# A three-stage RMSNorm-transpose prologue, and a later place for the reciprocal broadcasts, in a two-layer decoder trunk

### Which function is being tuned?

```python
def rms_norm(x, g):
    return x * lax.rsqrt(jnp.mean(x * x, axis=-1, keepdims=True) + EPS) * g

for i in range(DEPTH):                       # DEPTH = 2, x: (8, 2048, 1024)
    h = rms_norm(x, pre_norm)
    if i % 2 == 0:
        # 3 groups (window, dilation): (128,1), (512,4), (2048,16); 16 heads of 64
        # o = sum_g softmax_g(lse_g) * o_g ; then (o * silu(z)) @ w_out
        h = dilated_attention_mixer(h, attn_w_in, attn_w_out, rel_bias)
    else:
        h = s5_mixer(h, ...)
    x = x + rms_norm(h, post_norm)
```

### Which lines change?

`make_hT` is cut into three stages, which work on tiles t, t-1 and t-2 in one step, with three buffers each for the input, the scaled tile and the statistics. The squares go to a tile of their own (`jk`) and no longer into `xs`. In `finalize`, eight empty entries are put on the queue between the four `prep` and the four `span` closures; an empty entry uses up one iteration's turn, and costs nothing when the queue is flushed.

```diff
@@ make_hT
+    NS = 3
+    xt = E(nc.sbuf_tensor("xt_" + name, [128, NS, D], F32))
+    xs = E(nc.sbuf_tensor("xs_" + name, [128, NS, D], F32))
+    jk = E(nc.sbuf_tensor("jk_" + name, [128, D], F32))
+    st = E(nc.sbuf_tensor("st_" + name, [128, NS, 4], F32))
...
-    for tt in range(NT):
-        sl = tt % 2
+    def stage1(tt):
+        sl = tt % NS
         B.S.dma("sp", xt[:, sl, :], src[tt * 128:(tt + 1) * 128, :], d_x[sl],
                 [src_res[tt]] if src_res else (), [r_xt[sl]])
-        B.act(xs[:, sl, :], xt[:, sl, :], AF.Square, [r_xt[sl]], [r_xs[sl], r_st[sl]],
-              accum_out=st[:, sl, 0:1])
-        rms_rstd(B, st[:, sl, 0:1], st[:, sl, 1:2], r_st[sl], r_st[sl])
+        B.act(jk[:, :], xt[:, sl, :], AF.Square, [r_xt[sl]], [r_jk, r_st[sl]], accum_out=st[:, sl, 0:1])
+        B.ts("dve", st[:, sl, 1:2], st[:, sl, 0:1], 1.0 / D, ALU.mult, [r_st[sl]], [r_st[sl]],
+             s2=EPS, op1=ALU.add)
+
+    def stage2(tt):
+        sl = tt % NS
+        B.act(st[:, sl, 1:2], st[:, sl, 1:2], AF.Sqrt, [r_st[sl]], [r_st[sl]])
+        B.recip(st[:, sl, 1:2], st[:, sl, 1:2], [r_st[sl]], [r_st[sl]])
         B.ts("dve", xs[:, sl, :], xt[:, sl, :], st[:, sl, 1:2], ALU.mult,
              [r_xt[sl], r_st[sl]], [r_xs[sl]])
+
+    def stage3(tt):
+        sl = tt % NS
         for half in range(2):
             bk = half + 2 * (tt % 2)
...
+    for t in range(NT + 2):
+        if t < NT:
+            stage1(t)
+        if 0 <= t - 1 < NT:
+            stage2(t - 1)
+        if 0 <= t - 2 < NT:
+            stage3(t - 2)
@@ finalize
                 for s in range(4):
                     dq.append(lambda s=s: prep(s))
+                for _ in range(8):
+                    dq.append(None)
                 for s in range(4):
                     dq.append(lambda s=s: span(s))
```

More of the change, by code:

```diff
@@ L398, in make_hT @@
     E = scope
[L399 to L405, removed]
-    for tt in range(NT):
-        sl = tt % 2
+    NS = 3
[3 more added lines that the diff above has]
+    st = E(nc.sbuf_tensor("st_" + name, [128, NS, 4], F32))
+    r_xt = [B.R("xt%d" % i) for i in range(NS)]
+    r_xs = [B.R("xs%d" % i) for i in range(NS)]
+    r_st = [B.R("st%d" % i) for i in range(NS)]
+    r_jk = B.R("jk")
+    d_x = [ctx["new_dsem"]("d_x%s%d" % (name, i)) for i in range(NS)]
+    def stage1(tt):
+        sl = tt % NS
         B.S.dma("sp", xt[:, sl, :], src[tt * 128:(tt + 1) * 128, :], d_x[sl],
                 [src_res[tt]] if src_res else (), [r_xt[sl]])
-        B.act(xs[:, sl, :], xt[:, sl, :], AF.Square, [r_xt[sl]], [r_xs[sl], r_st[sl]],
-              accum_out=st[:, sl, 0:1])
-        rms_rstd(B, st[:, sl, 0:1], st[:, sl, 1:2], r_st[sl], r_st[sl])
+        B.act(jk[:, :], xt[:, sl, :], AF.Square, [r_xt[sl]], [r_jk, r_st[sl]], accum_out=st[:, sl, 0:1])
[5 more added lines that the diff above has]
+        B.recip(st[:, sl, 1:2], st[:, sl, 1:2], [r_st[sl]], [r_st[sl]])
         B.ts("dve", xs[:, sl, :], xt[:, sl, :], st[:, sl, 1:2], ALU.mult,
              [r_xt[sl], r_st[sl]], [r_xs[sl]])
+    def stage3(tt):
+        sl = tt % NS
         for half in range(2):
```

### What did one profiled run look like?

How to read it: one execution, slowest core, us unless ns; L and a number is a source line. 1 busy time by engine, 2 the same in 40 slices (tenths; PEclk the granted TensorE clock), 3 DMA queues, 4 the chain that set the end, 5 groups by cost and what they waited for, 6 DMA issues and landing times.

```text
span 2988.1 us, 34213 instructions; the slowest of 8 cores (2972.7 to 2988.1 us)
## 1 busy us (share of the span) xinstructions
PE 1803.4 (60%) x10032; PEld 933.8 (31%) x10032; DVE 1317.1 (44%) x3149; ACT 914.2 (31%) x1500; POOL 244.0 (8%) x180
## 2 busy tenths in 40 slices
PE   2487778877787877778846208349431404087856
PEld 1233333333333333333412008226211202054322
DVE  4414142342413334142333687532566565634743
ACT  1245455353544545455443100112000101012332
POOL 0100000000000000000013200000000000001425
PEclk9995967768587785958758655569755555568978
DMA  3220201102011110201005200221000000002026
GB/s 93 81 68 1 67 15 43 39 15 60 8 50 32 36 47 8 60 15 43 8 14 179 98 0 1 78 92 29 1 0 1 1 0 1 1 29 87 27 93 196
DMA packets 125046, 128.25 MB, mean 43 GB/s; under 512 B 4160, under 2 KB 110912, under 8 KB 124480
## 3 DMA queue, kind: packets, MB, share of 16 engines
q1 hardware_dynamic: 120256, 109.29, 12.3%
q0 software_dynamic: 4608, 16.78, 1.4%
HBM read 109.28 MB, written 16.78 MB: 42 GB/s over the span
## 4 chain that ended last, share of the span: by engine, by line
PE 49%; DVE 23%; ACT 9%; issue 9%; DMA 5%; POOL 3%; DVEq 1%; ACTq 0%; SPq 0%; POOLq 0%
PE ps L177 40%; PE ps L669 5%; DVE zt L200 4%; DVE Zb L200 4%; ACT OA L195 4%; DVE hT L206 3%; DVE T L200 3%; PE ps L662 3%; PE ps L182 2%; DVE VA L217 1%; POOL yt_t L200 1%; ACT PT L195 1%; DVEq L366 1%; DMA out<-yt_t 1%; DVE RHL L200 1%
## 5 line engine op out<-in xcount | busy, mean ns | idle before, releaser
L177 PE MATMUL ps<-hT,w0s_bf 128*128 128x512 bf16 x2560 | 599.7, 397 | 35.6 <-POOL VA L222 12.7
L177 PEld LDWEIGHTS ps<-hT,w0s_bf 128*128 128x128 bf16 x2560 | 256.0, 101 | 371.0 <-issue 103.9
L200 DVE TENSOR_TENSOR LT<-ps,BT 128x512 f32<-128x512 f32 x384 | 264.0, 691 | 203.7 <-PE ps L177 137.6
L195 ACT ACTIVATE PT<-LT 128x512 bf16<-128x512 f32 x384 | 240.5, 629 | 250.5 <-DVE LT L200 152.2
L177 PE MATMUL ps<-Sb,Cmb 64*128 64x64 bf16 x512 | 97.0, 276 | 356.3 <-DVE Sb L217 356.3
L669 PE MATMUL ps<-PT,VA 128*128 128x32 bf16 (+3 forms) x1536 | 254.1, 286 | 45.2 <-ACT PT L195 32.5
L200 DVE TENSOR_TENSOR RHL<-OA,RHL 1x512 bf16<-1x512 f32 x64 | 43.6, 681 | 432.4 <-ACT RHL L195 432.4
L200 POOL TENSOR_TENSOR GT<-OA,SZ 64x512 bf16<-64x512 f32 x64 | 80.7, 1261 | 1351.5 <-DVE OA L200 1351.5
L177 PE MATMUL ps<-QK 64*128 64x256 bf16 (+1 forms) x768 | 185.1, 343 | 7.2 <-ACT SZ L195 7.2
L177 PE MATMUL ps<-WO,GT 128*128 128x512 bf16 x512 | 123.9, 401 | 93.3 <-ACT WO L195 61.6
L669 PEld LDWEIGHTS ps<-PT,VA 128*128 128x128 bf16 (+1 forms) x1536 | 144.9, 147 | 100.6 <-issue 99.0
(11 more groups left out here) (130 smaller groups left out, 2357.9 us busy)
## 6 DMA issues: line engine op xcount, KB each, us to landing
w0s_st<-w SPq DMA_DIRECT2D x80, 512.0 KB, 3.9
xt_t<-x SPq DMA_DIRECT2D x32, 512.0 KB, 4.3
xt_a<-x SPq DMA_DIRECT2D x16, 512.0 KB, 3.5
x<-yt_t POOLq DMA_DIRECT2D x16, 512.0 KB, 5.0
xt_b<-x SPq DMA_DIRECT2D x16, 512.0 KB, 3.2
out<-yt_t POOLq DMA_DIRECT2D x16, 512.0 KB, 5.0
BT<-bias SPq DMA_DIRECT2D x8, 768.0 KB, 5.4
wo0s_st<-wo SPq DMA_DIRECT2D x4, 1024.0 KB, 8.5
```

The costliest lines, as they stand in the source:

```text
L177: return e.matmul(out, lhsT, rhs, start=start, stop=stop)
L195: return e.activation(out, in_, func, **kw)
L200: return e.tensor_tensor(out, in0, in1, op)
```

### How fast was the old version?

| | before |
|---|---|
| time, median of 2 runs | 3005.36 us (2990.88 to 3019.84) |
| profiled execution: time | 2989.7 us |
| profiled execution: span, slowest core | 2988.1 us (cores 2972.7 to 2988.1) |
| mean granted TensorE clock, cores | 0.712 to 0.715 |
| TensorE matmul busy | 1803.4 us (60%) |
| VectorE busy | 1317.1 us (44%) |
| ScalarE busy | 914.2 us (31%) |
| GpSimd busy | 244.0 us (8%) |

### What was expected?

The prediction took VectorE to set the prologues' pace and TensorE to wait for denominators in each head pair's middle. 2989.7 - 41 (prologues) - 16 (delayed broadcasts) gave about 2932 us, between 2900 and 2968.

### What happened to the run time?

The changed kernel takes 2927.14 us (median of 11 executions) against 2990.35 us (median of 10) for the kernel before, measured beside it on the same chip, about 63 us less. The two profiled executions differ by 65.5 us (2989.7 to 2924.16 us).

A forecast was written before the change was run, and what follows sets the result against it.

The forecast's parts named there:

- the main cause: RMSNorm-transpose prologue ahead of each layer: VectorE sets its pace, and three stages remove its waits of 0.40 and 1.34 us.
- 41 us for the prologues: Both RMSNorm-transpose prologues: about 1.45 us less per tile over some 30 tiles, 43 us, less 2 or 3 for filling.
- 16 us for the later broadcasts: Middle of each head pair: two iterations gained for each of eight pairs, 21 us, of which 16 kept after broadcasts collide.
- about 0.1 us in place of each wait: Prologue tile on VectorE: both waits go except about 0.1 us between instructions each, leaving 4.8 to 5.0 us per tile.
- the filling of the pipeline: Both prologues: filling the three-stage pipeline takes back 2 or 3 us of the 43 us gained.
- The step that failed: Middle of each head pair: eight iterations of delay let two iterations, 1.3 us each, run inside TensorE's 10.43 us gap.
- The feared half clock: Some 130 us of projections: altered rhythm leaves TensorE at half clock, costing 65 us or more, near 3000 us; chance 0.05.

### Why was the prediction right, and which of its terms were not?

The prediction said 2932 us, between 2900 and 2968, and 2927.14 us were measured. The range and the main cause were right. That the total came so close is luck: its two terms, 41 us for the prologues and 16 us for the later broadcasts, were off by 16 and 11 us in opposite directions.

**The main cause was named rightly.** VectorE set the pace of the RMSNorm-transpose prologue, which stands once ahead of each layer, and twice per tile of 128 tokens it stood in its own program order behind a result of another engine: 0.40 us for ScalarE's square root and 1.34 us for TensorE's transposes. Such a wait can be filled with another tile's work only if the program issues that work ahead of the waiting instruction, and three tiles' work in one step does so. With three buffers but the old order a tile kept its 6.39 us and both waits, and the kernel its 2991.99 us; with the new order, and the broadcasts where they were, the kernel took 2936.46 us against 2991.13 us, and the two prologues were 55.5 us shorter in sum. The Trainium skill, "PSUM — Partial Sum Buffer", section "Engine vs sequencer instructions", says that the queues of ScalarE, VectorE and GpSimd are "strict FIFO". The trace agrees: in the old order VectorE stood idle for both waits in every tile that was read. The new prologue is the main cause of the 63 us, as it brings 56.8 us of them.

**The size of that term was too small: 41 us forecast, 56.8 us measured.** The prediction left about 0.1 us in place of each wait, and took 1.45 us off a tile (its own figures, 1.74 less twice 0.1, would give 1.54). In fact a tile fell by 1.92 us, from 6.38 to 4.46 us. The two waits are 0.40 + 1.34 = 1.74 us of it. The other 0.18 us is that at both places the instruction now starts before the recorded end of the one ahead: the evictions out of PSUM start at 42.28 us, the scaling ahead of them (41.62 for 0.75) ends at 42.37, an overlap of 0.09 us in place of a gap, and twice 0.09 is 0.18. With two stages, where only the transposes' wait goes, a tile took 4.95 us, which is 6.38 - 1.34 - 0.09. Fifteen intervals of 1.92 us in each of the two prologues make 57.6 us. So the filling of the pipeline, for which 2 or 3 us had been taken off, costs, by this estimate, under 1 us in both together.

**The term of the delayed broadcasts was too large: 16 us forecast, 4.9 us measured.** In the middle of each head pair TensorE waited some 10 us for the first head's denominators, ahead of the first matmul that broadcasts their reciprocals, and eight empty queue entries put the broadcasts off. The step that failed was that two iterations run inside the gap, and that two iterations of 1.3 us are therefore gained per head pair. The two iterations do run there. But, first, they are iterations of the group in which a step of TensorE takes 0.95 us (239.06 to 240.01 in the changed kernel), not the 1.3 us read a little later in another group. Second, once these two iterations have run early, the broadcasts are the only work that is ready at the end of the gap: with only two empty entries the denominators were ready at 265.58 us and the next exponential at 267.08 us, and with eight entries TensorE has nothing to do for those 1.5 us. Two times 0.95 less 1.5 is 0.4 us per head pair, or 3 us over eight, as an estimate; the eight stretches between the two heads' copies out of PSUM, where the delay acts, became 3.5 us shorter (355.6 to 352.1 us), and the attention part as a whole 4.9 us, or 5.4 us in a run with the delay alone. The broadcasts themselves, about 1 us each, cost the same where they now stand, among iterations in which TensorE is full. The run with two entries instead of eight shows it: it keeps the two iterations in the gap, fills most of the slot, and shortens the eight stretches by 14.2 us and the attention part by 16.4 us (the kernel 2976.94 us against 2991.13 us). So most of the 16 us were to be had, with another length of the delay; two entries together with the new prologue were not run.

**The feared half clock didn't come.** The slower case was that the altered rhythm would leave the projections behind the prologue at 1.2 GHz. The granted clock of the first 93 us of projections of layer 0 is 0.98 before and after, and the stage behind the second prologue lasts 135.5 us before and 135.7 after. TensorE's busy time in that prologue is 30.43 of 79.50 us (38%) instead of 31.04 of 107 us (29%). The loads run there at 106 GB/s instead of 79, and in layer 0's prologue none of VectorE's waits from 30 to 88 us, 0.7 us in all, was for a load. The clock did fall in a place that the prediction didn't name: the last dilation group of the first head pair, at 0.50 instead of 0.79. That group lasts 7.2 us instead of 7.1 in the median of the head pairs, so it cost next to nothing.

### What carries over to other kernels?

Read the limiting engine's idle brackets: on an engine that runs in order, each bracket that names another engine is what one stage of software pipelining may take away (here 1.34 us with one stage, 0.40 us with the next), and more buffers without a new order took away nothing. An operation that is put off should go into a slot where its engine has nothing else ready, and not as far away as possible (here two iterations of delay gained 14.2 us in the stretches concerned, and eight gained 3.2). A wait that disappears under one name and returns under another (here TensorE waited 83.8 us less for denominators and 72.2 us more for exponentials) has only been renamed. Two terms of a sum that are both wrong can give a right total, so the stages are worth checking one by one against the barriers.

### What did the runs show of the hardware that was not expected?

Some of VectorE's instructions without a wait overlap by 0.08 to 0.09 us in the records: the evictions end at 41.37 us (37.82 for 3.55), and the next instruction starts at 41.29. Others don't: eight evictions of 0.35 us each take 3.55 us, so they start 0.46 us apart, with some 0.1 us between one's end and the next one's start. What tells the two cases apart was not tried.

TensorE's PV matmuls of 128 columns ran at two different paces at one and the same granted clock of 0.50. In the changed kernel (core 5, timeline of TensorE):

```profile
240.09 0.31 PE L689 MATMUL ps<-PT,VA 128*128 128x128 bf16 x1
240.20 0.31 PE L682 MATMUL ps<-PT,VA 128*128 128x128 bf16 x1
240.30 0.31 PE L689 MATMUL ps<-PT,VA 128*128 128x128 bf16 x1
...
241.20 0.50 PE L682 MATMUL ps<-PT,VA 128*128 128x128 bf16 x1
241.41 0.50 PE L689 MATMUL ps<-PT,VA 128*128 128x128 bf16 x1
...
242.60 0.50 PE L682 MATMUL ps<-PT,VA 128*128 128x128 bf16 x1
242.81 0.50 PE L689 MATMUL ps<-PT,VA 128*128 128x128 bf16 x1
```

They start 0.11 us apart up to 240.30 and 0.21 us apart from 241.20 on. The step between them is the change from the first dilation group to the second, and it moved with the iterations when the change brought them forward. In the code, the first group writes 128 neighbouring columns of PSUM, and the second every fourth column. The second group also goes to another bank from block to block, but the two matmuls at 242.60 and 242.81 write the same columns of one bank and are 0.21 us apart as well. That the stride of the output is the reason was not tried by itself, so it stays an inference.
